# The first four weight units after the cached sequences wait for the eighth sequence's natural pages

### What does this kernel compute?

```python
latent = jnp.concatenate([past_latent.astype(latent_new.dtype), latent_new], axis=1)
k_nope = jnp.einsum('bsc,chd->bshd', latent, w_uk)
v = jnp.einsum('bsc,chd->bshd', latent, w_uv)
k = _rmsnorm(jnp.concatenate([k_nope, broadcast(krope)], axis=-1), g_qk_k)   # then rope
p = jax.nn.softmax(s, axis=-1)                                               # s = q.k * scale
o = jnp.einsum('bhqk,bkhd->bqhd', p, v)
...
m = _rmsnorm(mem, norm_mem)
k = _rmsnorm((m @ w_xk).reshape(B, N, XA_HEADS, XA_HEAD), g_xk)
v = (m @ w_xv).reshape(B, N, XA_HEADS, XA_HEAD)
```

### What does the change do?

In each layer SyncE waits, before it issues those weight units, until the 16 natural pages of the eighth sequence have landed. Nothing else differs; the second `sem_inc` is what a second wait needs beside it in this kernel.

```diff
@@ -338,6 +338,8 @@
                             sp.dma_start(mg[:, :, 0:NM], memt).then_inc(mg_in, 16)
                 sp.wait_ge(sems["mix_heads"], l + 1)
                 sp.wait_ge(stored, 16 * (STORES * l + 5))
+                sp.sem_inc(passed["sp"], 1)
+                sp.wait_ge(lat_in[(B - 1) % 2], 16 * PAGES * (l * (B // 2) + (B - 1) // 2 + 1))
                 sp.sem_inc(passed["sp"], 1)
                 before_xk = U_IN + U_MK + U_MV + U_OUT + U_XQ
                 load_units(before_xk - U_IN, U_IN)
```

### Where does the old version spend its time?

How to read it: one execution, slowest core, us unless ns; L and a number is a source line. 1 busy time by engine, 2 the same in 40 slices (tenths; PEclk the granted TensorE clock), 3 DMA queues, 4 the chain that set the end, 5 groups by cost and what they waited for, 6 DMA issues and landing times.

```text
span 1257.2 us, 23960 instructions
## 1 busy us (share of the span) xinstructions
PE 1208.9 (96%) x9212; PEld 1086.8 (86%) x9212; DVE 800.7 (64%) x1347; ACT 511.8 (41%) x925; POOL 198.2 (16%) x342
## 2 busy tenths in 40 slices
PE   6999999979999899999999999999899999999998
PEld 6987867769997799999999777777699969999998
DVE  6677675765774776654556857756667567766442
ACT  5232433253352455643432324233444334665331
POOL 2252422410000000000012723334000000000000
PEclk9999999989999999999999999999899999999999
DMA  9635764743579545554574556558346793545552
GB/s 369 223 84 159 232 185 146 233 170 134 180 295 371 204 179 180 173 196 169 191 257 180 158 166 196 164 167 285 114 160 235 302 393 113 199 169 190 178 181 89
DMA packets 76913, 250.40 MB, mean 199 GB/s; under 512 B 11473, under 2 KB 46625, under 8 KB 56449
## 3 DMA queue, kind: packets, MB, share of 16 engines
q1 hardware_dynamic: 61408, 197.22, 44.4%
q0 software_dynamic: 13424, 45.47, 11.1%
q10 hardware_dynamic: 1968, 6.18, 1.2%
HBM read 241.60 MB, written 7.46 MB: 198 GB/s over the span
## 4 chain that ended last, share of the span: by engine, by line
PE 79%; DVE 7%; DMA 5%; issue 4%; ACT 3%; PEld 1%; POOL 0%; POOLq 0%; SPq 0%; DVEq 0%; ACTq 0%; PEldq 0%
PE ps L1491 50%; PE ps L1500 19%; DMA ring<-in_units 3%; DMA big<-in_pages 2%; PE ps L1771 2%; DVE ring_r L786 1%; PE ps L1934 1%; PEld ps L1491 1%; DVE ssn L1128 1%; PE ps L1730 1%; PE ps L1731 1%; ACT big_r L466 1%; DVE rB L809 1%; DVE xg_r L802 1%; ACT qkA L466 1%
## 5 line engine op out<-in xcount | busy, mean ns | idle before, releaser
L1491 PE MATMUL ps<-qkA_r,ring_r 128*128 128x264 f32 x880 | 251.2, 285 | 0.0
L1500 PE MATMUL ps<-wuq_b,latT 128*128 128x260 f32 x1024 | 249.3, 394 | 1.1 <-ACT sc L466 0.9
L1500 PEld LDWEIGHTS ps<-wuq_b,latT 128*128 128x128 f32 x1024 | 192.7, 194 | 46.6 <-issue 14.6
L387 POOL DMA_DIRECT2D big<-in_pages x256 | 138.4, 541 | 213.2 <-DVEq L750 182.7
L1491 PEld LDWEIGHTS ps<-qkA_r,ring_r 128*128 128x128 f32 x880 | 167.2, 190 | 0.0
L1491 PE MATMUL ps<-big_r,ring_r 128*128 128x264 f32 x512 | 145.5, 284 | 0.0
L786 DVE TENSOR_TENSOR ring_r<-ring,latT_r 128x2048 fp32r<-128x2048 f32 x41 | 94.0, 2292 | 55.0 <-ACT latT_r L466 54.2
L466 ACT ACTIVATE latT_r<-ring 128x2048 fp32r<-128x2048 f32 (+1 forms) x43 | 80.7, 1876 | 105.0 <-DMA ring<-in_units 105.0
L466 ACT ACTIVATE qkA<-ps 128x512 f32<-128x512 f32 x86 | 51.0, 593 | 150.6 <-PE ps L1500 139.9
L1491 PE MATMUL ps<-xg_r,latT_r 128*128 128x264 f32 (+1 forms) x384 | 109.8, 286 | 0.0
L1128 DVE TENSOR_REDUCE ssn<-qkA 128x8 f32<-128x512 f32 x86 | 59.0, 686 | 70.2 <-ACT qkA L466 65.6
(11 more groups left out here) (378 smaller groups left out, 2881.7 us busy)
## 6 DMA issues: line engine op xcount, KB each, us to landing
ring<-in_units SPq DMA_DIRECT2D x135, 1024.0 KB, 4.9
big<-in_pages POOLq DMA_DIRECT2D x256, 144.0 KB, 3.4
latT<-in_pages SPq DMA_DIRECT2D x256, 128.0 KB, 2.7
big<-in_units SPq DMA_DIRECT2D x12, 1024.0 KB, 9.7
mat<-in_mats POOLq DMA_DIRECT2D x2, 2048.0 KB, 12.0
mat<-in_units SPq DMA_DIRECT2D x4, 1024.0 KB, 8.7
xg<-in_memt SPq DMA_DIRECT2D x2, 1024.0 KB, 5.6
out_mk<-latT ACTq DMA_DIRECT2D x2, 1024.0 KB, 3.9
```

Of the source, the lines that this page charges most:

```text
L387: pool.dma_start(lat[:, s, pg, :], pages[bass.ds(at_page[pg] * DEPTH + l, 1), :, 256:544] .rearrange("a p n -> p (a n)")).then_inc(lat_in[ ...
L1491: ins = mm(out, a(i, k), b(j, k), start=first and k + n == 0, stop=last and k == KD - 1 and n == 2)
L1500: ins = mm(out, a, b, start=i == 0, stop=i == len(pairs) - 1)
```

### How long did it take before?

| what | us |
|---|---|
| time, median of 3 runs (lowest to highest) | 1258.04 (1253.97 to 1260.27) |
| span of the profiled execution | 1257.2 |
| TensorE matmul busy | 1208.9 (96%) |
| VectorE busy | 800.7 (64%) |
| ScalarE busy | 511.8 (41%) |

### Faster or slower?

The edit saved 0.79% of the run time.

The kernel now takes 1249.70 us (median of 4 runs, 1246.45 to 1250.57) against 1257.72 us before (median of 4); the ratio is 0.9921, with a 95% interval of 0.9897 to 0.9945 (here and below it is worked out apart from the medians, whose quotient is 0.9936 here). Five more rounds on another occasion gave 1249.39 us against 1256.99 us, 0.9943 (0.9920 to 0.9967). The span of the profiled execution fell from 1257.2 to 1248.6 us, TensorE's matmul busy time from 1208.9 to 1208.0 us.

What follows compares the result with a forecast made beforehand. TensorE was taken to bound the kernel, idle at the eighth sequence's end in both layers. Terms -5.0 - 5.9 - 2 + 1.5 gave about -11 us: 1247 us, within 1240 to 1256 us; chance 0.76 of over 0.5% faster.

Steps and rivals of the forecast that it cites:

- The main cause: End of the eighth sequence, both layers: SyncE's 4 MB of units delay the last pages; ACT waits 5.00 and 6.77 us.
- The first layer's term: End of the eighth sequence, first layer: last page lands about 258.0 us, ACT ready at 259.04, wait shrinks by 5.0 us.
- The second layer's: End of the eighth sequence, second layer: last page lands about 878.7 us instead of 884.59, wait shrinks by 5.9 us.
- The clock's term: Stretches behind each idle time: granted clock of 0.50 and 0.62 should fall less, gaining 2 us for both layers.
- The price: Units start some 7 us later; ACT waits 1 to 2 us for the first in the second layer; 1.5 us in sum.
- The sum: Both layers' shorter waits, the clock and the later units together: -5.0 - 5.9 - 2 + 1.5, about -11 us.
- The rival: Pages late for other reasons, delayed units cost ACT about 4 us a layer: 1266 us; slower overall had chance 0.05.

### Why was the prediction right, and which of its terms were off?

**The main cause held.** The claim was that SyncE's four weight units, 4 MB, stood in the way of the eighth sequence's last natural pages, and that ACT and then TensorE waited for these. Runs show it. With the units held back until the pages have landed, ACT's waits of 5.00 us (first layer) and 6.77 us (second) are gone, and the kernel goes from 1257.72 to 1249.70 us, ratio 0.9921 (0.9897 to 0.9945). With the hold in one layer alone the wait vanishes there and stays in the other (6.29 us left in the second layer, or 4.93 us in the first). With one, two and three of the units issued ahead of the pages the waits come back as 0, 2.33 and 4.21 us in the first layer and as 1.30, 3.48 and 7.09 us in the second.

**The first layer's term, 5.0 us, was right at its place.** It was ACT's whole wait, because the pages were to land before ACT was ready for them, and so they did. With the matmuls matched one by one between the traces, TensorE stood 5.1 us earlier there, at the first matmul with a weight unit.

**The second layer's, 5.9 us, was a little small.** The landing of the last page was put at 3.4 us after the end of its issue. But the 3.4 us are the median over the whole kernel, counted from the start of the issue, and that median takes in pages that land beside other transfers (up to 9.9 us in these stretches before the change). With the units held back the pages took 2.4 to 2.7 us from the start, so that in the second layer they had all landed by 877.13 us, before ACT came for them at 877.49 us, and the whole 6.77 us went. TensorE gained 7.2 us up to the first matmul with a weight unit. The Trainium skill's page "DMA: Bandwidth & Descriptors", section "Anatomy of one DMA — SWDGE (gpsimd) path", gives about 2.0 us of fixed cost plus the bytes at 436 GB/s; for 144 KB that makes an estimate of 2.3 us, and the 2.4 us that the fastest pages took in this trace agree.

**The clock's term, 2 us, was not the first layer's to have.** The granted clock of 0.50 and 0.62 behind the idle time did rise to 1.00, and the 32 matmuls that follow the transposes (the values), 3.64 us in the first layer and 2.86 us in the second before, took 1.93 us in both. In the first layer nothing of that remained: TensorE then waited 1.42 us and 2.03 us for DVE, whose sums and splits set the pace there. In the second layer the lead grew from 6.5 to 7.9 us over these matmuls and shrank to 7.2 us by the first matmul with a unit. Here a clock term belonged in the sum only where TensorE was what the others waited for; and over the whole run the clock did not rise, as the sum below shows.

**The price, 1.5 us for units that come later, was put too high.** The first unit landed 5.2 and 4.7 us after its issue, where 4 to 5 us were forecast. ACT waited for it 0.94 us in the second layer and not at all in the first.

**The sum came some 3 us too large, and the time fell into the range all the same.** The two places give 5.1 + 7.2 = 12.3 us, where 11 us were forecast (1247 us). The times show less: 8.0 us between the medians, 7.6 us when the change was timed again (ratio 0.9943, 0.9920 to 0.9967, which leaves room for a gain of under 0.5%), and 8.7 us from the holds in one layer alone (0.998 and 0.9951) added up. Chance in the granted clock doesn't explain the missing 4 us. With a straight line of time over mean granted clock laid through the runs, of one slope for all kernels (42 runs before the change, 14 after it, 10 with each single hold), it can be taken out: at the same clock the change gains 8.4 us (95% interval 7.6 to 9.3), the hold in the first layer alone 3.3 us and in the second alone 4.8 us (each give or take 1.0).

That is about what TensorE waits less. Its idle time over the whole span, span less matmul busy, is 48.3 us before, and 40.6 and 38.6 us in two profiles of the changed kernel, 7.7 and 9.7 us less; with the hold in the first or the second layer alone it is 3.5 and 5.2 us less. At the two places its waits fell by 8.1 us: from 5.19 + 0.81 to 1.42 + 2.03 us in the first layer and from 6.29 + 0.16 to 0.85 us in the second. The other 4 us of the 12.3 are the same matmuls run at a higher clock there, and the run as a whole doesn't keep them: the median of the runs' mean granted clocks is 0.985 before and after. In one profile of the changed kernel the clock is 0.50 from 275 to 280 us, where TensorE is busy throughout, and the lead falls from 5.1 to 4.0 us; in the other it falls from 7.2 to 5.6 us behind the first matmuls with units of the second layer. Why the clock falls at new places when it is spared the old ones isn't shown. So there is luck in the number: the clock's 2 us were not gained over the run, the first layer's 5 us not in full, and the second layer's term and the price, set too low and too high, made up for a part.

**The rival, that the pages are late for another reason, fell.** It would have left ACT's waits in place and made the kernel 1266 us. That only the order of the issues counts and not the bytes fell too: one unit ahead of the pages costs ACT 0 and 1.30 us, not 5 and 7.

### What carries over to other kernels?

A prefetch that is issued because its buffer is free can delay a transfer that is needed sooner, even from another queue, if both use the same full DMA engines; look for an engine idle on a DMA in a stretch where the DMA share is 1.0, and ask which of the bytes in it could come later. Holding the prefetch back is cheap where its first consumer is further off than one landing; here 1 MB could even stay ahead at little cost (1.30 us of ACT's wait in one of the two layers; 1250.87 against 1249.70 us). Size the gain by the landing on free engines, and then look at what the gaining engine waits for next. A higher clock at one place is a gain only if the mean clock of the run rises too; here it didn't.

### What was not expected of the hardware?

- Two queues did not share the full engines by bytes but nearly by packets: 245 packets of 7.5 KB against 233 of 3.0 KB in the same 6 us. So 3 MB of units made the pages about as late as 4 MB did (waits of 4.21 and 7.09 us against 5.00 and 6.77 us). The Trainium skill's page "DMA: Bandwidth & Descriptors", section "Queues, rings and completion order", says that an engine goes round the queues that have work and switches at packet boundaries; this trace agrees, with the counts above.
- One kernel's time follows the granted clock of its run: of 25 runs of the kernel before, the fastest, 1253.81 us, had a mean of 0.988, and the slowest, 1266.58 us, one of 0.977. That spread is wider than the change's whole effect. Matched matmuls show where a gain arises (5.1 and 7.2 us), but not that it is kept: compared at the same clock, the runs show 8.4 us.
